# Prompt attention of a hybrid decoder step: the value copies on ScalarE, and expert rows shared out anew between two stages

**Trace summary.** How to read it: one execution, slowest core, us unless ns; L and a number is a source line. 1 busy time by engine, 2 the same in 40 slices (tenths; PEclk the granted TensorE clock), 3 DMA queues, 4 the chain that set the end, 5 groups by cost and what they waited for, 6 DMA issues and landing times. The chain is left out here.

```text
span 4219.1 us, 33125 instructions
## 1 busy us (share of the span) xinstructions
PE 3375.1 (80%) x12703; PEld 2273.1 (54%) x12703; DVE 2659.8 (63%) x3901; ACT 603.6 (14%) x1485; POOL 1483.0 (35%) x868
## 2 busy tenths in 40 slices
PE   7979999959856888889998694122899996899990
PEld 6858888847644333367776573112644446544430
DVE  2350000676987666564556689999777679856668
ACT  2430000101222211200000101222300004200010
POOL 0000000013533656433445435886233322322236
PEclk9989999989978888899999897555699995699995
DMA  5424444457966999999989877998499998899999
GB/s 164 136 90 153 147 160 143 133 204 278 402 269 245 424 423 424 395 337 339 354 328 368 333 296 295 410 419 338 189 421 420 423 374 285 308 424 423 424 423 371
DMA packets 367904, 1317.40 MB, mean 312 GB/s; under 512 B 19541, under 2 KB 237302, under 8 KB 238594
## 3 DMA queue, kind: packets, MB, share of 16 engines
q0 software_dynamic: 124416, 939.58, 54.8%
q1 hardware_dynamic: 242542, 375.35, 25.1%
q10 hardware_dynamic: 788, 0.36, 0.0%
HBM read 1308.38 MB, written 6.83 MB: 312 GB/s over the span
## 5 line engine op out<-in xcount | busy, mean ns | idle before, releaser
L231 POOL DMA_INDIRECT area<-in_peer_u_dram,area x544 | 941.9, 1731 | 1994.6 <-POOLq L1328 907.7
L242 DVE CUSTOM_DVE_ANT_0 area<-area 128x2048 f32<-128x2048 f32 x544 | 1230.7, 2289 | 276.7 <-DMA area<-in_peer_u_dram,area 274.8
L1719 PE MATMUL PS<-area 128*128 128x512 f32 x2048 | 879.3, 592 | 0.0
L248 DVE SCALAR_TENSOR_TENSOR area<-area 128x2048 f32<-128x2048 f32 x288 | 677.0, 2351 | 194.2 <-DMA area<-in_peer_v_dram,area 168.1
L231 POOL DMA_INDIRECT area<-in_peer_v_dram,area x288 | 483.1, 1678 | 686.5 <-DVE area L248 595.6
L1719 PEld LDWEIGHTS PS<-area 128*128 128x128 f32 x2048 | 389.1, 190 | 489.8 <-issue 489.8
L1705 PE MATMUL PS<-area 128*128 128x64 f32 x1024 | 243.0, 425 | 333.5 <-issue 233.0
L1133 PE MATMUL PS<-area 128*128 128x256 f32 (+1 forms) x2048 | 474.4, 394 | 16.3 <-DMA area<-in_w_in_dram 11.3
L1133 PEld LDWEIGHTS PS<-area 128*128 128x128 f32 x2048 | 390.2, 191 | 98.3 <-DMA area<-in_w_in_dram 11.8
L1705 PEld LDWEIGHTS PS<-area 128*128 128x128 f32 x1024 | 225.7, 329 | 351.8 <-issue 261.4
L1182 DVE TENSOR_TENSOR area<-area,PS 128x256 f32<-128x256 f32 (+1 forms) x32 | 14.0, 438 | 457.7 <-PE PS L1143 457.7
(11 more groups left out here) (296 smaller groups left out, 2605.7 us busy)
## 6 DMA issues: line engine op xcount, KB each, us to landing
area<-in_peer_v_dram SPq DMA_DIRECT2D x128, 1024.0 KB, 9.1
area<-in_w_in_dram SPq DMA_DIRECT2D x56, 2048.0 KB, 8.2
area<-in_w_out_dram SPq DMA_DIRECT2D x16, 2048.0 KB, 9.0
area<-in_peer_wq_dram SPq DMA_DIRECT2D x16, 2048.0 KB, 9.5
area<-in_w_att_up_dram SPq DMA_DIRECT2D x16, 1024.0 KB, 5.7
area<-in_w_lru_up_dram SPq DMA_DIRECT2D x16, 1024.0 KB, 8.2
area<-in_peer_u_dram,area POOLq DMA_INDIRECT x544, 11.0
area<-in_x_prompt_dram SPq DMA_DIRECT2D x8, 1024.0 KB, 7.1
```

What stands on the lines that cost most here:

```text
L231: g_.indirect_dma_start(ring[SLOT[c]], None, io[("peer_u", "peer_v")[table]][0], bass.IndirectOffsetOnAxis(ap=slot_col(eid0, eid1, tb, j), ...
L242: v.tensor_tensor_reduce(row, row, Xn[(0, 1, 0, 0, 1)[tb]], 1.0, 0.0, ALU.mult, ALU.add, act).then_inc(s_used, 1)
L248: v.scalar_tensor_tensor(dst, row, act, dst, ALU.mult, ALU.add).then_inc(s_used, 1)
L1719: ins = pe.matmul(PS[:, 4 * b + q, :], spread[i // 32][:, i % 32, P * b:P * (b + 1)], vrows[n % 3][:, 512 * q:512 * (q + 1)], start=False, ...
```

**Timings so far.**

| | us |
|---|---|
| median of 3 runs (4226.3 to 4227.65) | 4227.62 |
| the profiled execution: its own time | 4220.9 |
| its span in the trace | 4219.1 |
| PE (TensorE) busy, share of the span | 3375.1 (80%) |
| DVE (VectorE) busy | 2659.8 (63%) |
| ACT (ScalarE) busy | 603.6 (14%) |
| POOL (GpSimd) busy | 1483.0 (35%) |
| HBM read | 1308.38 MB, 312 GB/s over the span |

**Computes.**

```python
def _diff_attend(q, k, v, mask, lam):
    s = jnp.einsum('bqgrcd,bkgcd->bgrcqk', q, k) * (HEAD_DIM ** -0.5)
    s = jnp.where(mask, s, -jnp.inf)
    p = jax.nn.softmax(s, axis=-1)
    w = p[:, :, :, 0] - lam * p[:, :, :, 1]
    return jnp.einsum('bgrqk,bkgv->bqgrv', w, v)

# experts: 128 rows of 8 KB from each of two tables, for every position
u = p['peer_u'][eid]
act = jax.nn.gelu(jnp.einsum('tkd,td->tk', u, xt), approximate=False)
coef = gate * act
return jnp.einsum('tk,tkd->td', coef, p['peer_v'][eid])
```

**Patch.** ScalarE instead of VectorE copies the values of the prompt's attention out of PSUM, in both halves, after the copy of the weights in each of its steps. In half 1 stage 3 uses two rows a step instead of one (32 in all instead of 16); stage 4 uses 19 and 7 rows per pair instead of 22 and 8 (104 in all instead of 120). The sum of the two stages stays 136.

```diff
@@ stage 3, vector @@
-                    def take(it):
-                        h, qb = its[it]
-                        v.wait_ge(s_pv, b0 + it + 1)
-                        v.tensor_copy(attT[g][:, h, q_cols(qb)], PS[:, 7, 0:P]).then_inc(s_att, 1)
...
-                        if it >= 1:
-                            take(it - 1)
                         if it < len(its):
                             use_some(v, columns)
@@ stage 3, scalar @@
+                    def take(it):
+                        h, qb = its[it]
+                        act.wait_ge(s_pv, b0 + it + 1)
+                        act.activation(attT[g][:, h, q_cols(qb)], PS[:, 7, 0:P], ACT.Copy).then_inc(s_att, 1)
+
                     exps(0)
-                    for it in range(len(its)):
+                    for it in range(len(its) + 1):
                         if it + 1 < len(its):
                             exps(it + 1)
-                        take_weights(it)
+                        if it < len(its):
+                            take_weights(it)
+                        if it >= 1:
+                            take(it - 1)
@@ order of the stages @@
-            stage3(g, 1 if g else 0)
+            stage3(g, 2 if g else 0)
             if g:
-                stage4(22, 8)
+                stage4(19, 7)
```

**Predicted.** Transfers at 424 GB/s were taken to bound stage 4, VectorE the step in stage 3 of half 1. 35 us saved less 2 lost plus 3 saved gave 36 us saved, about 4192 us, range 4180 to 4208 us.

**Outcome.** Faster: a run takes 0.88% less time than it did.

The changed kernel takes 4188.23 us (median of 4 runs, 4185.44 to 4190.94), the kernel before 4226.96 us in the 4 runs that stand beside it: a ratio of 0.9912, 95% interval 0.9894 to 0.9929, or 38.7 us less. The profiled execution spans 4187.0 us, against 4219.1 us before. That is only 32.1 us less, as the one profiled before took 4220.9 us, less than its median, and the one profiled after took 4189.86 us, more than its median.

A forecast was written before the change was run, and what follows sets the result against it.

The forecast's parts named there:

- The total, 36 us saved: Whole kernel: 35 us saved in stage 4, 2 lost and 3 saved in stage 3, about 4192 us.
- Stage 3 of half 1: VectorE sets the step; sixteen more rows add 36.5 us, replacing 36.8 us of copy and waiting; 2 us lost.
- Stage 4: Transfers bound each pair; four fewer rows save 10 us a pair, 40 over four, 35 after giving back 5.
- TensorE close behind: In stage 4 TensorE, busy 96 to 97 us a pair, holds it at 105 to 106, giving back about 5.
- Half 0: In stage 3 no row fills the copy's place; its 16 times 0.29 us and some waiting save 3 us.
- The way to the other side: VectorE's wait becomes another; stage 3 grows 36.5 us, stage 4 saves only 20; about 4244 us; chance of slower 0.03.

**Why the prediction came out as it did.**

The main cause of the outcome is the copy's move to ScalarE, in both halves: with the copy on ScalarE and the rows left where they were, the kernel took 4183.93 us, 41.8 us less than the 4225.74 us of before in the same job, and the whole change took 38.7 us less. The move of the rows adds no gain to it: the ratios to the kernel before are 0.9893 (0.9877 to 0.9910) without it and 0.9912 (0.9894 to 0.9929) with it. With the rows moved and the copy left on VectorE the kernel took 4243.79 us, 18 us more than before.

**The total, 36 us saved.** Measured were 38.7 us. In the profiled executions the three stages saved 30.1 us in stage 4 and 9.6 us in stage 3 of half 0 and lost 2.1 us in stage 3 of half 1, 37.6 us together. The prediction had 35, 3 and 2 us. Two of its terms were wrong in opposite directions, and that they nearly cancel is luck.

**Stage 3 of half 1: sixteen more rows take the place of the copy and its wait, and small gaps leave 2 us lost.** The size held: 116.6 us became 118.7, as VectorE got 36.5 us of rows for 36.8 us of copy and waiting. The reason for the loss did not: the trace shows no wait ahead of any row, and the 2 us are at the stage's end, where ScalarE now makes the last copies. There VectorE's work ended 2.8 us before the stage, against 0.3 us before. The two moves taken singly show the exchange. The copy alone brought the stage from 116.6 to 84.6 us, 32.0 less, and the second row a step brought it back to 118.7, 34.1 more. So the prediction had the right sum here, but by counting "nearly nothing" in this stage and the saving in stage 4 it credited the rows with what the copy had earned: the rows exchange 34 us in stage 3 for 31 in stage 4 (461.7 to 431.0 us).

**Stage 4: transfers set the pair, 35 us saved over four pairs.** The bound agrees with the runs, and the pair, counted at 105 to 106 us, went from 114.2 to 105.3 us with the DMA engines busy all the time. With only half of each row multiplied and summed on VectorE it still took 104.0 us, about the 103.8 us that its 44.0 MB need at 424 GB/s. The term was mis-sized, 30.1 us instead of 35, because the saving of a whole pair was taken four times: the three spans from softmax to softmax gave 8.9 us each, 26.7 together, the part ahead of the first softmax 4.1 us (68.3 to 64.2), and the part behind the last nothing (50.1 to 50.8). In that last part TensorE is busy for 42.7 of the 50.8 us and waits for the softmax in nearly all of the rest, and for no transfer; the DMA engines moved 377 GB/s there before and 355 after. Fewer rows could not shorten it. The Trainium skill, "Perfetto Trace Analysis", section "Roofline", puts the ceiling of a lone core at that of its 16 DMA engines, about 435 GB/s; the traces agree, with 424 GB/s as the most that a pair reached.

**TensorE close behind, which was to give back 5 us.** TensorE is close behind: in the three pairs of the changed kernel it was busy for 93.2 to 95.9 us, waited 6.2 to 7.9 us for the softmax and only 1.9 to 3.0 us for keys that were still being transferred. The part of its wait for the softmax that was taken to stay was 6.2 us, of 10.7 in one pair before. That it gives back 5 us of the four pairs is not shown. The changed kernel's pair took 1.5 us more than the 103.8 us of its transfers at 424 GB/s, but with VectorE's work halved and TensorE's left alone the pair took 104.0 us, and with the rows moved and the copy left on VectorE, where stage 4 has the same code, 104.3 us. What the 1.5 us are stays open. The 4.9 us by which the stage fell short of 35 lie at its two ends.

**Half 0: the copy's own time and some waiting, 3 us.** Too small: stage 3 of half 0 went from 47.8 to 38.2 us (38.4 with the copy moved alone). VectorE had 16 copies of 0.29 us there and 9.9 us of waiting for the values in front of them, 14.6 us together. The prediction counted less than the copies' own 4.7 us and nothing of the wait. The stage took 45.2 us in another execution of its old code (the kernel with only the rows moved) and 39.2 us in another of its new code (the kernel that sums half of each row), so the saving is 6 to 10 us.

**The way to the other side: another wait in place of the old one, 4244 us.** It did not occur in the changed kernel, where VectorE has no idle time ahead of any row of stage 3. The 4243.79 us of the kernel with only the rows moved are not this case, and that the two numbers agree is chance: there the wait for the values itself stayed, and grew from 32.1 to 47.1 us, as TensorE idled longer between its bursts and ran at a granted clock of 0.67 instead of 0.83. Stage 3 of half 1 grew by 51.4 us in it and not by 36.5, and stage 4 gave 34 us and not 20.

**What to carry to other kernels.**

An operation that waits in the middle of an engine's program order costs its wait as well as its length: here a copy of 0.29 us held VectorE for 2.3 us a step (36.8 us in 16 steps), and moving it to an engine with slack was worth 32 us in one stage, while work that stood behind it in the order did not fill the wait. Before work is moved from a stage bound by transfers into one with idle DMA engines, look whether the engine that uses the data has idle time at the place where the work is put; here it had none, and the move exchanged one stage's 31 us for 34 us of the other's. To see which part of a combined change earns the time, run each part alone: here one gave 41.8 us, the other cost 18, and together they gave 38.7.

**What the hardware showed beyond the expected.**

TensorE's clock went with the idling that VectorE's order of work left to it. In the same 400 matmuls of stage 3, half 1, the mean granted clock was 0.94 with the copy moved alone, 0.83 before, 0.80 after the whole change and 0.67 with the rows moved alone; for the same four kernels TensorE's idle time ahead of the weights was 20.4, 40.6, 39.7 and 74.9 us, and one matmul of the weights took 290, 356, 350 and 431 ns. These means mix stretches at the two levels, 2.4 and 1.2 GHz: sixteen matmuls took 2.05 us behind 1.02 us of idling (the copy moved alone) and 3.78 us behind 4.66 us (the rows moved alone). The Trainium skill, "TensorE: Matmul & The Clock Gate", section "What's actually happening", says that the array's clock is gated to half when it has been idle and released by activity; these traces agree.
